# Attention scores as 64-row products of two heads side by side, with small edits at both ends of a hybrid layer on eight cores

## Chip, cores and metric

The kernel runs on the 8 cores of one Trainium2 chip. Each core computes 512 of the 4096 tokens by itself; it also reads the 128 tokens ahead of its own (its halo), and no core waits for another. The metric is the device time of the slowest core in microseconds (us).

## What is computed

One layer: RMS norm of x with a gain, one input projection, two mixers, one output projection, RMS norm and residual. The change touches mainly the scores of mixer B:

```
h = rms_norm(x, pre_g);  proj = h @ w_in
A: u, v = gelu(...);  y_a = u * (causal(w_s) @ layer_norm(v) + b_s) * silu(z_a)
B: 8 query heads of 64 in 2 groups of 4 that share a key head and a value head,
   window 128 over blocks of 128 queries and 256 keys
   logits = q @ k^T * 64**-0.5 + rel_bias[t5_bucket(distance)]      (per head)
   m = max(max(logits), sink);  e = exp(logits - m)
   y_b = e / (sum(e) + exp(sink - m)) @ v * silu(z_b)
y = concat(y_a, y_b) @ w_out;  out = x + rms_norm(y, post_g)
```

## The kernel before, in words

**Products.** Every fp32 operand is split into a high and a low part of type fp32r, and a product is three products: high by high, high by low, low by high (`products`, L443, which issues most of TensorE's work at L447). ScalarE makes the high parts (`copy`, L698), VectorE the low parts by a subtraction. Each matmul comes with a load of its stationary operand (LDWEIGHTS, the rows of engine PEld).

**Stages.** `project_qkv` (L499) runs over eight tiles k of the model dimension and fills seven banks of PSUM with q (head by head pair, transposed) and k, v (token by token). The first two tiles are split finer (`project_early`, L473): the columns of w_in come in three pieces of 128 KB (`PARTS`: heads 0 to 3, heads 4 to 7, k and v; c is 0, 1, 2), so that work can start early. After k = 3, `sum_rel` (L458) makes one row of relative biases for all heads by one product of `rel_wide` and `onehot_r`, which have 64 rows (32 buckets, high and low). After k = 6, `sum_x` (L463) sums squares of x by five products of two columns. Then `project` (L522) runs over four groups of columns (VA, U, ZB, ZA) and four units each, and `project_y` (L644) over nine pieces of the output: two of 512 columns for token blocks 0 to 2, and 512, 256, 256 for block 3 (`OUT_CHUNKS`, L266).

**Order on TensorE.** The attention of four blocks n is laid by hand between the products of the projections: `at(j, step)` puts a step behind product group j. `score(n)` stands at 8 + 22n, `turn_probs` 14 and 17 groups later, `attend` 24 later. All other engines have a program written out call by call, with semaphores between them.

**Scores.** q lies transposed in `q_t`, 64 rows of an even head above 64 rows of an odd one. `stack_q_hi` and `stack_q_lo` (L766, L1082) build for each head a stationary operand of 128 rows, high part on 64 rows and low part on the other 64, with two instructions of 64 partitions each; `k_stack` has the high part of a key group on both halves of the partitions, and the low part likewise. So two products of 128 rows per head (L575) give all four combinations: 16 products of 256 columns for a block. `soft_max` (L1111) waits for `scored` (eight products for a half of the heads), adds `bias`, and takes the maximum against `neg_sink`. `copy_attention` and `leave_attention` (L800, L1153) take the result out of PSUM into `yb_t`.

**Start.** SyncE issues the loads in order: `gain` (128 x 8, L292), the three early pieces of w_in for k = 0 (L298), x tile 1, and so on; ScalarE issues x tile 0. TensorE runs 11 warm-up products on a constant tile (`warm_up`, L451). ScalarE waits for `gain` and x tile 0 and makes the high part of x; VectorE waits for `gain` and then for the first piece of w_in (`split_first`, L981), and the other pieces' high parts are ScalarE's.

**End.** After each output piece ScalarE sums squares (L839) and VectorE multiplies by the post gain (L1221). `finish` (L1235) sums the pieces, makes the reciprocal root in four short instructions, and adds the residual piece by piece (L1256). For the last block that is three additions (512, 256, 256), each followed by a store: the first and third are issued by SyncE (L330), the middle one (`BESIDE`) by ScalarE (L946).

Of the kernel before, what the change touches and what calls it, by code (L numbers as in the profile page):

```python
# [7 lines left out]
F32 = mybir.dt.float32  # L8
# [18 lines left out]
def build(nc, x_t, x_rows, halo_mask, pre_g, w_in, ln_g, ln_b, w_spatial, b_spatial, sinks, rel_bias, w_out,  # L27
# [21 lines left out]
    with ctx:  # L49
# [12 lines left out]
        gain = sb(ctx, "gain", [P, KT])  # L62
        neg_sink = sb(ctx, "neg_sink", [P, H])
        halo_add = sb(ctx, "halo_add", [P, 1])
        bias = sb(ctx, "bias", [P, H, P])
# [35 lines left out]

        o_lo = sb(ctx, "o_lo", [HD, H // 2, 2, P])
        over = ExitStack()
# [38 lines left out]
        onehot = sb(over, "onehot", [2 * BUCKETS, P])  # L142
        onehot_r = sb(over, "onehot_r", [2 * BUCKETS, P], F32R)
        rel_wide = sb(over, "rel_wide", [2 * BUCKETS, P], F32R)
        ones = sb(over, "ones", [P, P], F32R)
# [10 lines left out]
        over.close()  # L156
        q_stack = sb(ctx, "q_stack", [P, H, P], F32R)

# [14 lines left out]

        o_heads = pv[:, :, :].rearrange("p g (a j q) -> p (g a) j q", a=2, j=2)
        proj_b = ctx.enter_context(nc.psum_tensor("proj_b", [P, HALF], F32))
# [43 lines left out]
        var_set, power_set, powers_set = (sem(s) for s in ("var_set", "power_set", "powers_set"))  # L219
        first_bias_set = sem("first_bias_set")  # L220
        v_stepped, v_step_hi, v_step_lo = (sem(s) for s in ("v_stepped", "v_step_hi", "v_step_lo"))
        early_in, early_hi_set, early_lo_set = ([[sem(f"{s}{k}_{c}") for c in range(3)] for k in range(2)]
# [44 lines left out]
        OUT_CHUNKS += [(OWN - 1, 0, HALF), (OWN - 1, HALF, HALF + HALF // 2), (OWN - 1, HALF + HALF // 2, D)]  # L267
        BESIDE = len(OUT_CHUNKS) - 2
        PARTS = [slice(0, 2 * P), slice(2 * P, BW), slice(BW, QKV)]
# [12 lines left out]
        def _(sp):  # L282
# [8 lines left out]

            sp.dma_start(gain[:, :], pre_g).then_inc(gain_in, 16)  # L292
            for k in range(KT):
                if k:
                    sp.dma_start(xt_raw[:, 1, k, :], x_tiles[k]).then_inc(xt_in[k], 16)
                if k < EARLY:
                    for c, cols in enumerate(PARTS):
                        sp.dma_start(wq_raw[:, wq_place(k), 1, cols], wq_rows[k][:, cols]).then_inc(early_in[k][c], 16)  # L298
                else:
                    sp.dma_start(wq_raw[:, wq_place(k), 1, :], wq_rows[k]).then_inc(wq_in[k], 16)  # L300
                if k == 2:
                    for c in range(2):
# [22 lines left out]

            for o, (t, a, e) in enumerate(OUT_CHUNKS):
                if o == BESIDE:
                    continue
                sp.wait_ge(out_set, o + 1)
                sp.dma_start(out[t, :, a:e], xs[:, t % 2, a:e]).then_inc(out_stored[t % 2], 16)  # L330
                if e == D and t + 2 < OWN:
                    sp.wait_ge(out_stored[t % 2], 32)
                    sp.dma_start(xs[:, t % 2, :], x_rows[t + 3]).then_inc(xs_in[t % 2], 16)
            for j in range(2):
                sp.wait_ge(out_stored[j], 16 * len([o for o, c in enumerate(OUT_CHUNKS) if c[0] % 2 == j and o != BESIDE]))
            sp.wait_ge(beside_stored, 16)

        @block.gpsimd
        def _(pool):
# [6 lines left out]
                               pattern=[[1, P]], channel_multiplier=-1).then_inc(keys_set, 1)  # L346

            pool.wait_ge(xt_in[3], 16)
            pool.dma_start(neg_sink[:, :], sinks[0].partition_broadcast(P)).then_inc(sinks_in, 16)
            pool.dma_start(halo_add[:, :], halo_mask).then_inc(halo_in, 16)  # L350
# [88 lines left out]
        def _(pe):  # L439
# [11 lines left out]
            def warm_up():  # L451

                pe.wait_ge(ones_set, 1)
                for _ in range(11):
                    pe.matmul(proj_b[:, :], ones[:, :], ones[:, :].unsqueeze(1).to_broadcast([P, 4, P]),
                              start=True, stop=True)
# [105 lines left out]
            def score(n):  # L562
                if n == 0:

                    pe.wait_ge(q_copied, H // 2)
                else:

                    pe.wait_ge(max_set, n)
                    pe.wait_ge(p_lo_set, 2 * n)
                pe.wait_ge(q_stacked, n + 1)  # L570
                pe.wait_ge(k_stacked, min(n, 1) + 1)
                for h in range(H):
                    for part in range(2):
                        moving = k_stack[:, part * G + h // GH, n:n + 2, :].rearrange("p s k -> p (s k)")
                        last = pe.matmul(wide[:, h // 2, (h % 2) * 2 * P:(h % 2 + 1) * 2 * P], q_stack[:, h, :], moving,  # L575
                                         start=(part == 0), stop=(part == 1))
                    if h % GH == GH - 1:
                        last.then_inc(scored, 1)
# [117 lines left out]
        def _(act):  # L696
# [69 lines left out]
            def stack_q_hi(n):  # L766
                if n == 0:
                    act.wait_ge(q_copied, H // 2)
                else:

                    act.wait_ge(scored, 2 * n)
                for j in range(2):
                    rows = slice(HD * j, HD * j + HD)
                    copy(q_stack[rows, j::2, :], q_t[rows, n, :, :]).then_inc(q_hi_set, 1)

# [168 lines left out]
            t, a, e = OUT_CHUNKS[BESIDE]  # L944
            act.wait_ge(out_set, BESIDE + 1)
# [3 lines left out]
        def _(dve):  # L949
# [31 lines left out]
            def split_first():  # L981
                own, halo = slice(P, TOKENS), slice(0, P)
                dve.wait_ge(early_in[0][0], 16)
                dve.tensor_copy(wq[:, wq_place(0), 0, PARTS[0]], wq_raw[:, wq_place(0), 1, PARTS[0]]).then_inc(early_hi_set[0][0], 1)
                early_lo(0, 0)
                dve.wait_ge(xt_hi_set, 1)
                x_lo(0, own).then_inc(xt_own_lo_set, 1)
# [45 lines left out]
            def split(g, i):  # L1033
                dve.wait_ge(w_hi_set, split_count(g, i))
                dve.tensor_tensor(ring_part(ring, g, i, 1), ring_part(ring_raw, g, i, 1),  # L1035
                                  ring_part(ring, g, i, 0).bitcast(F32), ALU.subtract).then_inc(w_lo_set, 1)

            def spread_rel():

                low = slice(BUCKETS, 2 * BUCKETS)  # L1040
                dve.wait_ge(rel_in, 32)
                link(dve.tensor_copy(rel_parts[:, :], rel[:, :]))
                link(dve.tensor_tensor(rel_parts[low, :], rel[low, :], rel_parts[low, :].bitcast(F32), ALU.subtract))
                dve.wait_ge(onehot_in, 32)
                dve.tensor_copy(rel_wide[:, :].rearrange("b (h r) -> b h r", h=H),
                                rel_parts[:, :].bitcast(F32).unsqueeze(2).to_broadcast([2 * BUCKETS, H, P // H])).then_inc(rel_parts_set, 1)
                dve.tensor_copy(onehot_r[:, :], onehot[:, :]).then_inc(rel_parts_set, 1)

# [104 lines left out]
            def leave_attention(n):  # L1153
                dve.wait_ge(o_lo_copied, n + 1)
                for j in range(2):
                    last = dve.tensor_tensor(yb_t[HD * j:HD * j + HD, n, :, :], o_heads[0:HD, :, j, :], o_lo[:, :, j, :],
                                             ALU.add)
                last.then_inc(o_read, 1)
# [100 lines left out]
            dve.wait_ge(gain_in, 16)  # L1259
            split_first()  # L1260
# [11 lines left out]
            dve.wait_ge(sinks_in, 16)  # L1272
            link(dve.tensor_scalar(neg_sink[:, :], neg_sink[:, :], -1.0, None, ALU.mult))
            for i in range(PAIRS - 1):
# [133 lines left out]
```

## Time and profile before

| what | value |
|---|---|
| median of the runs (us) | 208.46 |
| runs (us) | 208.1, 208.46, 228.78 |
| profiled execution: its own time / span of its slowest core (us) | 209.15 / 206.9 |
| spans of the eight cores (us) | 205.0 to 206.9 |
| mean granted TensorE clock of the cores | 0.992 to 0.996 |
| PE busy | 198.7 us, 96% of the span, 1010 products |
| DVE, ACT, POOL busy | 144.7, 116.2, 46.5 us |
| DMA | 25.78 MB, mean 125 GB/s |

The profile is of one execution on core 1, the slowest. Its own time is 2.25 us over the span (what lies around the program) and 0.7 us over the median. A matmul is pipelined: its row says how long it took from start to end, while the next starts earlier, so the cost of one in a row of many is the distance between starts.

### The profile page before, as it was taken

To read this page: it belongs to the slowest core of one execution; us is meant where nothing else is said; L and a number is where in the kernel's file an instruction comes from. 1 tells how busy PE (TensorE), PEld (TensorE's weight loads), DVE (VectorE), ACT (ScalarE), POOL (GpSimd) and SP (SyncE) were. 2 spreads that over 40 slices of the span, in tenths; PEclk is the share of its full clock that TensorE was granted. 3 is DMA by queue.
4 is the path that set the end of the run, shared out by engine and by line. 5 is a ranking of instruction groups with operands and counts; after the bars stand their busy time and mean duration, and the time that the engine had idled before them with its cause. 6 is when DMAs were issued, how large, how long until landed. Compare 5 with 4: busy or idle time off the path is not lost.

```text
span 206.9 us, 2749 instructions; the slowest of 8 cores (205.0 to 206.9 us)
## 1 busy us (share of the span) xinstructions
PE 198.7 (96%) x1010; PEld 166.8 (81%) x1010; DVE 144.7 (70%) x250; ACT 116.2 (56%) x218; POOL 46.5 (22%) x44
## 2 busy tenths in 40 slices
PE   7899999999999999999999999999999999999970
PEld 6599888988888878888888888788888788888860
DVE  0678398999988998697599979849624835452423
ACT  4368374738999459935995774395305561411120
POOL 1003000005900900402039926666000000000000
PEclk9999999999999999999999999999999999999996
DMA  5999798296050860000852205891058202323203
GB/s 107 272 286 295 232 306 286 55 276 207 2 105 6 218 182 0 0 3 13 209 183 51 55 2 104 204 235 68 0 78 226 101 3 101 101 101 105 101 0 101
DMA packets 14428, 25.78 MB, mean 125 GB/s; under 512 B 1408, under 2 KB 4544, under 8 KB 14416
## 3 DMA queue, kind: packets, MB, share of 16 engines
q1 hardware_dynamic: 13840, 24.55, 42.9%
q0 software_dynamic: 288, 0.60, 1.7%
q10 hardware_dynamic: 288, 0.46, 0.7%
q8 instruction: 8, 0.13, 0.2%
q14 instruction: 4, 0.03, 0.1%
HBM read 22.99 MB, written 2.62 MB: 124 GB/s over the span
## 4 chain that ended last, share of the span: by engine, by line
PE 93%; DMA 3%; DVE 1%; SPq 0%; issue 0%; ACT 0%; DVEq 0%
PE wide L447 21%; PE proj_a L447 21%; PE proj_b L447 21%; PE wide L511 6%; PE wide L575 4%; PE pv L613 4%; PE pv L514 3%; DMA wq_raw<-in_w_in 3%; PE proj_a L511 2%; PE wide L514 2%; PE wide L491 2%; PE wide L441 2%; PE pv L447 1%; PE pv L441 1%; PE pv L495 1%; PE wide L495 1%
## 5 line engine op out<-in xcount | busy, mean ns | idle before, releaser
L447 PE MATMUL wide<-ring,yt 128*128 128x512 f32 (+1 forms) x216 | 44.7, 367 | 0.0
L447 PEld LDWEIGHTS wide<-ring,yt 128*128 128x128 f32 x216 | 37.2, 189 | 6.8 <-DVE ring L1035 0.3
L447 PE MATMUL proj_b<-ring,xt 128*128 128x512 f32 x144 | 35.6, 394 | 0.0
L1035 DVE TENSOR_TENSOR ring<-ring_raw,ring 128x1024 fp32r<-128x1024 f32 x24 | 29.8, 1260 | 8.1 <-ACT ring L698 7.9
L447 PE MATMUL proj_a<-ring,xt 128*128 128x512 f32 x144 | 35.2, 393 | 0.0
L447 PEld LDWEIGHTS proj_a<-ring,xt 128*128 128x128 f32 x144 | 26.6, 188 | 5.4
L447 PEld LDWEIGHTS proj_b<-ring,xt 128*128 128x128 f32 x144 | 26.5, 188 | 5.3
L698 ACT ACTIVATE ring<-ring_raw 128x1024 fp32r<-128x1024 f32 x24 | 24.4, 1051 | 7.9 <-DMA ring_raw<-in_w_out 7.8
L372 POOL TENSOR_SCALAR_AFFINE_SELECT probs_t<-probs_t 128x512 fp32r<-128x512 f32 x16 | 14.6, 931 | 38.5 <-ACT probs_t L698 35.1
L839 ACT ACTIVATE squares_out<-wide 128x512 f32<-128x512 f32 (+1 forms) x9 | 4.9, 548 | 27.1 <-PE wide L447 27.1
L511 PE MATMUL wide<-xt,wq 128*128 128x512 f32 x54 | 15.3, 392 | 0.0
L1221 DVE TENSOR_TENSOR y_gained<-wide,post_gain 128x512 f32<-128x512 f32 (+1 forms) x9 | 5.6, 626 | 11.3 <-ACT squares_out L839 11.2
L447 PE MATMUL proj_a<-xt,ring 128*128 128x512 f32 x48 | 12.7, 396 | 0.0
L790 ACT ACTIVATE probs<-probs,row 128x128 f32<-128x128 f32 x32 | 12.4, 387 | 0.0
L698 ACT ACTIVATE wq<-wq_raw 128x768 fp32r<-128x768 f32 (+1 forms) x11 | 7.0, 651 | 8.7 <-DMA wq_raw<-in_w_in 8.7
L447 PE MATMUL proj_b<-xt,ring 128*128 128x512 f32 x48 | 11.8, 394 | 0.0
L514 PE MATMUL pv<-wq,xt 128*128 128x256 f32 x54 | 11.5, 281 | 0.0
L511 PEld LDWEIGHTS wide<-xt,wq 128*128 128x128 f32 x54 | 10.2, 189 | 1.6
L447 PEld LDWEIGHTS proj_b<-xt,ring 128*128 128x128 f32 x48 | 8.9, 188 | 1.8
L514 PE MATMUL wide<-wq,xt 128*128 128x256 f32 x36 | 10.1, 280 | 0.0
L447 PEld LDWEIGHTS proj_a<-xt,ring 128*128 128x128 f32 x48 | 8.5, 188 | 1.5
L1008 DVE TENSOR_TENSOR wq<-wq_raw,wq 128x768 fp32r<-128x768 f32 x6 | 5.8, 958 | 5.5 <-ACT wq L698 5.3
(155 smaller groups left out, 338.9 us busy)
## 6 DMA issues: line engine op xcount, KB each, us to landing
ring_raw<-in_w_in SPq DMA_DIRECT2D x16, 512.0 KB, 7.2
ring_raw<-in_w_out SPq DMA_DIRECT2D x8, 512.0 KB, 6.4
wq_raw<-in_w_in SPq DMA_DIRECT2D x6, 384.0 KB, 11.7
xt_raw<-in_x_turned SPq DMA_DIRECT2D x7, 320.0 KB, 9.0
xs<-in_x_rows SPq DMA_DIRECT2D x4, 512.0 KB, 5.4
out<-xs SPq DMA_DIRECT2D x7, 256.0 KB, 2.7
wq_raw<-in_w_in SPq DMA_DIRECT2D x6, 128.0 KB, 6.3
ws_raw<-in_w_spatial SPq DMA_DIRECT2D x1, 512.0 KB, 15.2
```

The lines of the kernel that those rows point to most:

```text
L372: pool.affine_select(out=probs_t[:, 1, part, heads, :], in_=probs_t[:, 0, part, heads, :].bitcast(F32), compare_op=ALU.is_ge, fill=0.0, ba ...
L441: return pe.transpose(target, source, ident[:, :])
L447: ins = pe.matmul(target, stationary(part), moving(w), start=(first and part == 0 and w == 0), stop=(last and part == 1))
L511: pe.matmul(q_banks[j], wq[:, wq_place(k), w, j * P:(j + 1) * P], xt[:, part, k, P:TOKENS], start=False, stop=stop)
L514: last = pe.matmul(kv_banks[slot], xt[:, part, k, token_slice(slot)], wq[:, wq_place(k), w, BW:QKV], start=False, stop=stop and slot >= 2)
L575: last = pe.matmul(wide[:, h // 2, (h % 2) * 2 * P:(h % 2 + 1) * 2 * P], q_stack[:, h, :], moving, start=(part == 0), stop=(part == 1))
L613: last = pe.matmul(pv[0:(2 - part) * HD, g, :], values, probs_t[:, s, part, GH * g:GH * g + GH, :].rearrange("p h q -> p (h q)"), start=(j ...
L698: return act.activation(target, source, ACTF.Copy, scale=scale)
L790: last = act.activation(probs[:, h, :], probs[:, h, :], ACTF.Exp, bias=neg_max[:, h:h + 1], accum_out=row_sum[:, h:h + 1])
L1008: dve.tensor_tensor(wq[:, wq_place(k), 1, :], wq_raw[:, wq_place(k), 1, :], wq[:, wq_place(k), 0, :].bitcast(F32), ALU.subtract).then_inc( ...
L1035: dve.tensor_tensor(ring_part(ring, g, i, 1), ring_part(ring_raw, g, i, 1), ring_part(ring, g, i, 0).bitcast(F32), ALU.subtract).then_inc( ...
L1221: dve.tensor_tensor(y_gained[:, t % 2, a:e], wide[:, o % 4, 0:e - a], post_gain[:, a:e], ALU.mult).then_inc(y_gained_set, 1)
```

## The change

Scores: `q_stack` holds high parts and low parts of a pair of heads separately, and a score is three products of 64 rows; the even head uses rows 0 to 63, the odd one rows 64 to 127, one behind the other, into two different banks. Per block that is 24 products of 64 rows in place of 16 of 128. Low by low is left out. The split of q is one instruction of 128 partitions on ScalarE and one on VectorE, in place of two each. The heads change places inside `probs` and the bias (within a group of four: even ones first), so `rel_parts` and `neg_sink` are written in that order by two strided instructions each in place of one, and the two additions of `leave_attention` read and write with other strides.

First loads: `gain` is issued behind the first piece of w_in; VectorE waits for it after its first two instructions; warm-up products 11 to 9. Position product: `rel_wide` and `onehot_r` have 128 rows, the lower 64 zeroed by two new GpSimd memsets. End: two additions of 512 columns and two stores of 256 KB for the last block; the last is ScalarE's. The output products, their squares and their gains stay in nine pieces.

```diff
-        o_lo = sb(ctx, "o_lo", [HD, H // 2, 2, P])
+        o_lo = sb(ctx, "o_lo", [HD, G, 2, 2 * P])
-        onehot_r = sb(over, "onehot_r", [2 * BUCKETS, P], F32R)
-        rel_wide = sb(over, "rel_wide", [2 * BUCKETS, P], F32R)
+        onehot_r = sb(over, "onehot_r", [P, P], F32R)
+        rel_wide = sb(over, "rel_wide", [P, P], F32R)
-        q_stack = sb(ctx, "q_stack", [P, H, P], F32R)
+        q_stack = sb(ctx, "q_stack", [P, 2, H // 2, P], F32R)
-        o_heads = pv[:, :, :].rearrange("p g (a j q) -> p (g a) j q", a=2, j=2)
+        o_heads = pv[:, :, :].rearrange("p g (j c) -> p g j c", j=2)
-        BESIDE = len(OUT_CHUNKS) - 2
+        STORES = [(t, a, a + HALF) for t in range(OWN) for a in (0, HALF)]
+        BESIDE = len(STORES) - 1
...
-            sp.dma_start(gain[:, :], pre_g).then_inc(gain_in, 16)
...
                     for c, cols in enumerate(PARTS):
                         sp.dma_start(wq_raw[:, wq_place(k), 1, cols], wq_rows[k][:, cols]).then_inc(early_in[k][c], 16)
+                        if k == c == 0:
+                            sp.dma_start(gain[:, :], pre_g).then_inc(gain_in, 16)
...
+            pool.memset(rel_wide[:, :].bitcast(F32), 0.0).then_inc(below_set, 1)
+            pool.memset(onehot_r[:, :].bitcast(F32), 0.0).then_inc(below_set, 1)
...
-                for _ in range(11):
+                for _ in range(9):
...
-                for h in range(H):
-                    for part in range(2):
-                        moving = k_stack[:, part * G + h // GH, n:n + 2, :].rearrange("p s k -> p (s k)")
-                        last = pe.matmul(wide[:, h // 2, (h % 2) * 2 * P:(h % 2 + 1) * 2 * P], q_stack[:, h, :], moving,
-                                         start=(part == 0), stop=(part == 1))
-                    if h % GH == GH - 1:
+                for pair in range(H // 2):
+                    g, half = pair // 2, pair % 2
+                    for q_part, k_part in ((0, 0), (0, 1), (1, 0)):
+                        for j in range(2):
+                            rows = slice(HD * j, HD * j + HD)
+                            moving = k_stack[rows, k_part * G + g, n:n + 2, :].rearrange("p s k -> p (s k)")
+                            last = pe.matmul(wide[:, 2 * g + j, half * 2 * P:(half + 1) * 2 * P],
+                                             q_stack[rows, q_part, pair, :], moving,
+                                             start=(q_part == k_part), stop=(q_part == 1))
+                    if half == 1:
                         last.then_inc(scored, 1)
...
-                for j in range(2):
-                    rows = slice(HD * j, HD * j + HD)
-                    copy(q_stack[rows, j::2, :], q_t[rows, n, :, :]).then_inc(q_hi_set, 1)
+                copy(q_stack[:, 0, :, :], q_t[:, n, :, :]).then_inc(q_hi_set, 1)
...
-                for j in range(2):
-                    rows, other = slice(HD * j, HD * j + HD), slice(HD * (1 - j), HD * (1 - j) + HD)
-                    dve.wait_ge(q_hi_set, 2 * n + 1 + j)
-                    last = dve.tensor_tensor(q_stack[other, j::2, :], q_t[rows, n, :, :],
-                                             q_stack[rows, j::2, :].bitcast(F32), ALU.subtract)
-                last.then_inc(q_stacked, 1)
+                dve.wait_ge(q_hi_set, n + 1)
+                dve.tensor_tensor(q_stack[:, 1, :, :], q_t[:, n, :, :], q_stack[:, 0, :, :].bitcast(F32),
+                                  ALU.subtract).then_inc(q_stacked, 1)
...
-                pieces = [(o, a, e) for o, (block, a, e) in enumerate(OUT_CHUNKS) if block == t]
-                last = pieces[-1][0]
+                last = max(o for o, c in enumerate(OUT_CHUNKS) if c[0] == t)
...
-                for o, a, e in pieces:
+                for a, e in ((0, HALF), (HALF, D)):
```

## Rows read from the trace of the kernel before

**Rows 1.** The page: busy time and share of engines; the granted TensorE clock in slices
```profile
PE 198.7 (96%) x1010; PEld 166.8 (81%) x1010; DVE 144.7 (70%) x250; ACT 116.2 (56%) x218; POOL 46.5 (22%) x44
...
PEclk9999999999999999999999999999999999999996
```

**Rows 2.** The waits: engine, what waited, releaser, us in total, times, longest
```profile
PE wide L491 <- ACT wq L698: 0.3, 1, 0.3
```

**Rows 3.** The page: chain that ended last, by engine
```profile
PE 93%; DMA 3%; DVE 1%; SPq 0%; issue 0%; ACT 0%; DVEq 0%
```

**Rows 4.** Timeline of PE, first score block: start, length, engine, line, count
```profile
51.11 2.07 PE L575 MATMUL wide<-k_stack,q_stack 128*128 128x256 f32 x16
53.01 0.86 PE L447 MATMUL proj_a<-ring,xt 128*128 128x512 f32 x3
```

**Rows 5.** Timeline of PE around the position product, the only one of 64 rows
```profile
25.05 0.28 PE L514 MATMUL pv<-wq,xt 128*128 128x256 f32 x1
25.26 0.32 PE L461 MATMUL proj_b<-onehot_r,rel_wide 64*128 64x128 f32 x1
25.52 0.50 PE L511 MATMUL proj_a<-xt,wq 128*128 128x512 f32 x1
25.85 0.86 PE L511 MATMUL wide<-xt,wq 128*128 128x512 f32 x3
```

**Rows 6.** Timeline of PEld (weight loads) around five products of two columns
```profile
39.13 0.64 PEld L469 LDWEIGHTS proj_b<-ones,x_sum_parts 128*128 128x128 f32 x5
39.69 0.19 PEld L511 LDWEIGHTS proj_a<-xt,wq 128*128 128x128 f32 x1
```

**Rows 7.** Timeline of PE, attention of block 0: 128 and 64 output rows
```profile
72.76 0.63 PE L613 MATMUL pv<-probs_t,v_prev 128*128 128x512 f32 x2
73.22 0.62 PE L613 MATMUL pv<-probs_t,v_step 128*64 128x512 f32 x2
```

**Rows 8.** Timeline of all engines, start of core 1
```profile
1.05 4.85 PE L455 MATMUL proj_b<-ones 128*128 128x512 f32 x11 [1.05 <-POOL ones L340]
...
3.88 0.72 ACT L698 ACTIVATE xt<-xt_raw,gain 128x512 fp32r<-128x512 f32 x1 [1.14 <-DMA xt_raw<-in_x_turned]
...
5.76 0.29 DVE L984 CAST wq<-wq_raw 128x256 fp32r<-128x256 f32 x1 [5.76 <-DMA wq_raw<-in_w_in]
...
6.20 0.47 PE L491 MATMUL proj_a<-xt,wq 128*128 128x512 f32 x1 [0.30 <-DVE wq L984]
...
7.57 0.40 PE L491 MATMUL wide<-xt,wq 128*128 128x512 f32 x1
7.75 0.75 ACT L698 ACTIVATE wq<-wq_raw 128x256 fp32r<-128x256 f32 x2 [3.15 <-DMA wq_raw<-in_w_in]
...
8.30 1.62 PE L491 MATMUL wide<-xt,wq 128*128 128x512 f32 x6 [0.34 <-ACT wq L698]
```

**Rows 9.** Timeline of PE, start of core 2
```profile
1.05 5.06 PE L455 MATMUL proj_b<-ones 128*128 128x512 f32 x11 [1.05 <-POOL ones L340]
5.92 0.62 PE L491 MATMUL proj_a<-xt,wq 128*128 128x512 f32 x1
6.34 0.43 PE L491 MATMUL wide<-xt,wq 128*128 128x512 f32 x1
```

**Rows 10.** The tile gain: time of its load from issue to landing
```profile
DMA to landing us min/median/max: 2.6/2.6/2.6
```

**Rows 11.** Timeline of all engines, the end
```profile
202.05 1.54 DVE L1256 SCALAR_TENSOR_TENSOR xs<-y_gained,small,xs 128x512 f32<-128x512 f32 x3
202.84 1.12 SPq L330 DMA_DIRECT2D out<-xs  x2
203.24 0.35 ACTq L946 DMA_DIRECT2D out<-xs  x1
```

**Rows 12.** Groups by line and form: DVE's additions of 512 and 256 columns
```profile
L1256 DVE SCALAR_TENSOR_TENSOR xs<-y_gained,small,xs 128x512 f32<-128x512 f32 x7 | 5.0, 749 | 0.1
L1256 DVE SCALAR_TENSOR_TENSOR xs<-y_gained,small,xs 128x256 f32<-128x256 f32 x2 | 0.9, 480 | 0.0
```

More of the change, by code:

```diff
@@ L63, in build @@
         neg_sink = sb(ctx, "neg_sink", [P, H])
+        sink_row = sb(ctx, "sink_row", [P, H])
         halo_add = sb(ctx, "halo_add", [P, 1])
@@ L220, in build @@
         first_bias_set = sem("first_bias_set")
+        below_set = sem("below_set")
         v_stepped, v_step_hi, v_step_lo = (sem(s) for s in ("v_stepped", "v_step_hi", "v_step_lo"))
@@ L324, in _ @@
                         sp.dma_start(xs[:, t, :], x_rows[t + 1]).then_inc(xs_in[t], 16)
-            for o, (t, a, e) in enumerate(OUT_CHUNKS):
+            for o, (t, a, e) in enumerate(STORES):
                 if o == BESIDE:
@@ L334, in _ @@
             for j in range(2):
-                sp.wait_ge(out_stored[j], 16 * len([o for o, c in enumerate(OUT_CHUNKS) if c[0] % 2 == j and o != BESIDE]))
+                sp.wait_ge(out_stored[j], 16 * len([o for o, c in enumerate(STORES) if c[0] % 2 == j and o != BESIDE]))
             sp.wait_ge(beside_stored, 16)
@@ L346, in _ @@
                                pattern=[[1, P]], channel_multiplier=-1).then_inc(keys_set, 1)
+            pool.memset(rel_wide[:, :].bitcast(F32), 0.0).then_inc(below_set, 1)
+            pool.memset(onehot_r[:, :].bitcast(F32), 0.0).then_inc(below_set, 1)
             pool.wait_ge(xt_in[3], 16)
-            pool.dma_start(neg_sink[:, :], sinks[0].partition_broadcast(P)).then_inc(sinks_in, 16)
+            pool.dma_start(sink_row[:, :], sinks[0].partition_broadcast(P)).then_inc(sinks_in, 16)
             pool.dma_start(halo_add[:, :], halo_mask).then_inc(halo_in, 16)
@@ L943, in _ @@
                     turned_hi(t + 2, 0)
-            t, a, e = OUT_CHUNKS[BESIDE]
+            t, a, e = STORES[BESIDE]
             act.wait_ge(out_set, BESIDE + 1)
@@ L985, in split_first @@
                 early_lo(0, 0)
+                dve.wait_ge(gain_in, 16)
                 dve.wait_ge(xt_hi_set, 1)
@@ L1036, in split, with paired, parity @@
                                   ring_part(ring, g, i, 0).bitcast(F32), ALU.subtract).then_inc(w_lo_set, 1)
+            def paired(tile):
+                return tile[:, :].rearrange("p (g j i) -> p g j i", g=G, j=2)
+            def parity(tile):
+                return tile[:, :].rearrange("p (g i j) -> p g i j", g=G, j=2)
             def spread_rel():
@@ L1041, in spread_rel @@
                 dve.wait_ge(rel_in, 32)
-                link(dve.tensor_copy(rel_parts[:, :], rel[:, :]))
-                link(dve.tensor_tensor(rel_parts[low, :], rel[low, :], rel_parts[low, :].bitcast(F32), ALU.subtract))
+                for j in range(2):
+                    last = dve.tensor_copy(paired(rel_parts)[:, :, j, :], parity(rel)[:, :, :, j])
+                link(last)
+                for j in range(2):
+                    last = dve.tensor_tensor(paired(rel_parts)[low, :, j, :], parity(rel)[low, :, :, j],
+                                             paired(rel_parts)[low, :, j, :].bitcast(F32), ALU.subtract)
+                link(last)
                 dve.wait_ge(onehot_in, 32)
-                dve.tensor_copy(rel_wide[:, :].rearrange("b (h r) -> b h r", h=H),
+                dve.wait_ge(below_set, 2)
+                dve.tensor_copy(rel_wide[0:2 * BUCKETS, :].rearrange("b (h r) -> b h r", h=H),
                                 rel_parts[:, :].bitcast(F32).unsqueeze(2).to_broadcast([2 * BUCKETS, H, P // H])).then_inc(rel_parts_set, 1)
-                dve.tensor_copy(onehot_r[:, :], onehot[:, :]).then_inc(rel_parts_set, 1)
+                dve.tensor_copy(onehot_r[0:2 * BUCKETS, :], onehot[:, :]).then_inc(rel_parts_set, 1)
             def copy_rel():
@@ L1155, in leave_attention @@
                 for j in range(2):
-                    last = dve.tensor_tensor(yb_t[HD * j:HD * j + HD, n, :, :], o_heads[0:HD, :, j, :], o_lo[:, :, j, :],
-                                             ALU.add)
+                    last = dve.tensor_tensor(yb_t[HD * j:HD * j + HD, n, :, :].rearrange("p (g a) q -> p g (a q)", g=G),
+                                             o_heads[0:HD, :, j, :], o_lo[:, :, j, :], ALU.add)
                 last.then_inc(o_read, 1)
@@ L1254, in finish @@
                 dve.wait_ge(y_gained_set, last + 1)
-                for o, a, e in pieces:
+                for a, e in ((0, HALF), (HALF, D)):
                     dve.scalar_tensor_tensor(out=xs[:, t % 2, a:e], in0=y_gained[:, t % 2, a:e], scalar=rstd_y,
                                              in1=xs[:, t % 2, a:e], op0=ALU.mult, op1=ALU.add).then_inc(out_set, 1)
-            dve.wait_ge(gain_in, 16)
             split_first()
@@ L1272, in _ @@
             dve.wait_ge(sinks_in, 16)
-            link(dve.tensor_scalar(neg_sink[:, :], neg_sink[:, :], -1.0, None, ALU.mult))
+            for j in range(2):
+                last = dve.tensor_scalar(paired(neg_sink)[:, :, j, :], parity(sink_row)[:, :, :, j], -1.0, None, ALU.mult)
+            link(last)
             for i in range(PAIRS - 1):
```

## The prediction

> **What bounds the kernel now.** I read the page first: PE is busy 96% of the span and no other engine over 70% [rows 1]. A busy share alone can mislead, since rows of matmuls overlap, so the second view was the chain that ended last: 93% of it is PE [rows 3]. The third was the waits: once the real products run, the longest wait that PE has on ACT is 0.3 us, at the second piece of w_in [rows 2]. So from about 8.3 us to 200 us TensorE runs product behind product. The time is when its first products can run, plus the sum of the distances between its products, plus the end. Work taken from ACT, DVE or POOL gains nothing in between; a microsecond more or less of TensorE is a microsecond of the time.
>
> Two prices of TensorE are needed. A product of 256 columns and 128 rows: sixteen of them last from 51.11 to 53.01 [rows 4], 1.90 us, 0.119 each. The smallest distance between two weight loads: with only two columns moving, five loads last from 39.13 to 39.69 [rows 6], 0.112 us each. So a product of 256 columns sits just above what its own weight load costs, and one of fewer columns is bound by the load. That load is the heart of the change: it needs fewer columns streamed, but 24 loads a block in place of 16.
>
> **The scores.** Before, a block costs 1.90 us. After, it has 12 pairs of products. The two of a pair use other rows of the array and other banks. What they cost together is not in the trace, as no product there runs beside another. The ends: if stream and load of the two lie side by side, a pair costs one slot, 12 x 0.119 = 1.43 us. If everything takes turns, the loads alone give 24 x 0.112 = 2.69 us, the streams 24 x 0.119 = 2.86. I take the first end, because both operands, both halves of the array and both banks are apart, and the program puts the two of a pair directly behind each other; this is a judgement, and it is the largest open term of the sum.
>
> On top comes the price of going to 64 rows and back. One place shows it: the position product, 64 rows and 128 columns [rows 5]. From the product ahead of it (25.05) to the second one behind it (25.85) are 0.80 us. Without the change of shape that would be 0.12 (256 columns), 0.11 (a product of 128 columns, bound by its load) and 0.23 (512 columns), 0.46 in all. So in and out cost 0.34 us: the next weight load begins only when the stream before is over, where in the rest of the trace it is under way while the product before it streams. Behind a product of 128 columns 0.05 of that was already paid as load time (0.11 against 0.06 of streaming); behind one of 256 it is not, so I take 0.39 us for each score block. Below, it may be nothing: the attention changes between 128 and 64 output columns in the array at the plain distance of 0.23 us a product (72.76 to 73.22 for two) [rows 7]. That is another kind of change, of columns and not of rows, so I keep the price that the 64-row product shows.
>
> A block then costs 1.43 + 0.39 = 1.82, 0.08 less than now; four blocks, 0.3 us less. With the loads in turn it is 2.69 + 0.39 = 3.08, 1.18 more, and four blocks 4.7 us more. With side by side and a free change of shape it is 1.43, and four blocks 1.9 us less.
>
> A rule to weigh here. The rows show that a weight load runs beside a product that uses the same 128 rows, since 0.119 us holds both [rows 4]. The Trainium skill ("TensorE: Matmul & The Clock Gate", Part 3) says that loads overlap products in flight only when their row groups differ. In the full array the trace disagrees; if it held for the 64-row halves, the next load of a half would wait for that half's product. "TensorEngine Tiling (Array Packing)" says that a change of tiling mode drains the engine, and by the trace this holds for the rows (the 0.34 us) and does not show for the columns.
>
> **Behind the scores.** One instruction of 128 partitions on ACT and one on DVE per block in place of two each, q ready a little earlier. Neither engine is what TensorE waits for [rows 2], so this gains nothing; were the cover gone, it would gain, not cost. `scored` comes with the 12th of 24 products; what is queued behind it on DVE is `soft_max`, whose results TensorE takes 14 groups later. If the block becomes 1.2 us longer, so does everything behind it, by the same amount and once. The new strides of `leave_attention` and the additional small instructions for `rel_parts` and `neg_sink` lie on DVE, under TensorE's 96% [rows 1].
>
> **The position product.** With 128 rows it costs its load, so the 0.34 us of going in and out are gone. The bounds are 0 and 0.34; I take -0.3 us, as the row is of this very product. The zeroing is two memsets on POOL, which is idle at the start; the product comes at 25 us.
>
> **The start.** Now the first w_in piece is what DVE waits for until 5.76, its high part is done at 6.05, and the first product starts at 6.20 [rows 8]. x tile 0 is on the chip at 3.88. The gain vector's load takes 2.6 us from issue to landing [rows 10], and the piece stands behind it in SyncE's queue; moved ahead of it the piece is issued one slot, about 0.45 us, earlier. Yet on core 1 the six products of that piece end at 7.8 and TensorE waits until 8.30 for the second piece, which lands at 7.75 [rows 8]. Ahead of the second piece stand the same two loads as before, in the other order, so it does not move. On the core that sets the time the gain is therefore nothing if the second piece stays as late, and up to 0.5 us if it comes earlier. On core 2 the eleven warm-up products run until about 5.9, and its first real products follow at once [rows 9]; nine end 0.85 us earlier, so there is a gain there, but this core is not the last. Against it: the gain vector now lands perhaps at 4.0 to 5.0, later than x tile 0 on core 1 (3.88), and ACT's 0.72 us for x come behind it [rows 8]; up to 0.3 us can be lost if that passes the piece. I take -0.2 us, from +0.3 to -0.5.
>
> The clock belongs to the start. Warm-up products are 0.42 us apart (on core 2 from 5.92 to 6.34 still) for 512 columns, which is the level of 1.2 GHz; later ones are 0.23 apart, the level of 2.4 GHz, and the slices show it granted in full [rows 1, 9]. With two products fewer, TensorE may be idle for some tenths of a microsecond before the first real ones. I leave it at nothing in the sum and take the case as a rival.
>
> **The end.** The last additions now cost 1.54 us from 202.05 [rows 11], of 749 and twice 480 ns [rows 12]. Two of 512, each starting some 0.08 before the other ends, last 2 x 0.75 - 0.08 = 1.42, so 0.1 us less. But the last store is 256 KB in place of 128 KB, and comes from ScalarE. Its data are ready 0.1 earlier and it has twice the bytes to move; 0.1 earlier to 0.3 later. I take -0.1 for the additions and nothing for the store.
>
> **The sum.** -0.3 (scores) - 0.3 (position product) - 0.2 (start) - 0.1 (end) = -0.9 us. The profiled execution took 209.15, 206.9 of it the span, and would take 208.2; the median of the runs is 0.7 below the profiled one, 208.46, so 207.5 us.
>
> **Rivals.** First, the halves do not help each other: the weight loads of the two halves take turns, or the next load of a half waits for its own product. Its place is the four score blocks. Price 24 x 0.112 + 0.39 - 1.90 = +1.18 us a block (waiting for the own product gives 12 x (0.112 + 0.119) + 0.39 - 1.90 = +1.26), 4.7 in all; with the other terms (-0.6) the time is 208.46 + 4.1 = 212.6 us. It decides as soon as a pair costs more than 0.126 us, since then 12 pairs and 0.39 pass the 1.90 of now. For it: the load costs 0.112 even when almost nothing streams [rows 6], so it looks like one resource. Against it: a load of 64 rows reads other partitions than its neighbour. 24%.
>
> Second, side by side and the change of shape hidden as in the attention [rows 7]: -1.9 - 0.6, 206.0 us. Against it stands the row of the only 64-row product. 10%.
>
> Third, the start loses: the high clock comes later on the core that is last, and some ten products of 512 columns cost 0.42 in place of 0.23. That is +1.9, with +0.3 for a late gain vector in place of -0.2: 207.5 + 2.4 = 209.9 us. For it: on core 2 products are still at the low level at 6.34 [rows 9]. Against it: TensorE still has nine products and then real ones with a short gap. 8%.
>
> **How the numbers follow.** The forecast has 58%. The range takes in the second rival and nearly all of the first: 205.8 to 212.7 us. A change of 2% (4.2 us), about what a measurement of this kernel can tell from none, would need 204.3 or 212.6. Slower by over 2% has half of the first rival and a rest for worse (each change of half draining the array): 14%. Faster by over 2% has 2%; within 2% 84%.
>
> **What would show it.** Right: score blocks of 24 products that take about 1.8 us, in the chain at four places; starts of the two of a pair nearly together; a position product of 128*128 and 0.46 us from the product ahead to the second one behind; first product before 6.0 on most cores, the second piece's landing unchanged; the last addition ending 0.1 us earlier behind the last product. Wrong: a block of 3.0 us or more with starts evenly 0.11 apart (first rival); 1.5 us (second); first products 0.42 apart for longer than now (third); or a wait of PE in the middle of the span, which would mean that ACT or DVE has become what it waits for.

## The result, and the profile after

The changed kernel is slower: ratio to the kernel before 1.0053, interval 1.0037 to 1.0068, some 1.1 us. Executions in which a die ran at a lowered clock are left out of all ratios here, and of their core spans only those at the full clock are counted; the median over all 15 executions, 210.28 us, is raised by them. The profiled execution took 208.42 us, 0.7 less than the one before, so one profile alone would have given the wrong answer. The view of the cores says more:

```profile
core 3: 205.0 us, clock 0.997
...
core 5: 206.2 us, clock 0.995
```

Seven cores took 204.0 to 205.0 us, where the eight of the kernel before took 205.0 to 206.9; core 5 took 206.2, and the slowest core is the time. Over all executions 23 of 100 core spans are 206.5 us or more (called long below), up to 208.0, against a median of 204.9. Of the kernel before 10 in 100 are (718 spans, up to 207.7, median 205.7); that share was 6 in one of its four series and 14 in two others, so small differences in it mean little. The change makes the usual core faster and gives a few cores of most executions a loss of about 2 us.

What that loss is stands in the timeline of PE on core 5 (start, length, line, count):

```profile
1.05 4.21 PE L462 MATMUL proj_b<-ones 128*128 128x512 f32 x9 [1.05 <-POOL ones L344]
6.20 0.79 PE L498 MATMUL proj_a<-xt,wq 128*128 128x512 f32 x1 [0.94 <-ACT xt L709]
6.79 0.63 PE L498 MATMUL wide<-xt,wq 128*128 128x512 f32 x1
7.22 0.63 PE L498 MATMUL proj_a<-xt,wq 128*128 128x512 f32 x1
...
8.50 2.30 PE L498 MATMUL wide<-xt,wq 128*128 128x512 f32 x7
```

From the second on the real products start 0.43 us apart, the level of 1.2 GHz; the clock record of this core begins with the high level at 9.64 us. On core 4, with the first real product at 5.54, they are 0.24 apart from the second on. What costs is the late clock, and hardly the late start: core 3 of the same execution starts later still.

```profile
6.30 0.50 PE L498 MATMUL proj_a<-xt,wq 128*128 128x512 f32 x1 [1.04 <-ACT xt L709]
6.64 0.40 PE L498 MATMUL wide<-xt,wq 128*128 128x512 f32 x1
```

Its next product comes 0.23 us behind, its clock record begins with the high level at 5.87, and its span is 205.0 us. Core 7 is alike: first real product at 6.48, high level at 5.93, span 204.9.

What held the first one on core 5 is seen in two lines of the timeline of all its engines:

```profile
4.79 0.29 DVE L993 CAST wq<-wq_raw 128x256 fp32r<-128x256 f32 x1 [4.79 <-DMA wq_raw<-in_w_in]
...
5.43 0.72 ACT L709 ACTIVATE xt<-xt_raw,gain 128x512 fp32r<-128x512 f32 x1 [2.69 <-DMA gain<-in_pre_norm_g]
```

The view of the tile `gain` on the same core has the vector's time from issue to landing:

```profile
DMA to landing us min/median/max: 4.2/4.2/4.2
```

The first piece of weights is there at 4.79 (5.76 on core 1 before), but now ACT waits for the gain vector until 5.43 (on core 1 before it began at 3.88) [rows 8, 10]. All eight cores wait for the vector now, until 4.6 to 5.7 us. Even so the first real product comes a little earlier than before, at 5.87 us against 6.01 on average of the eight.

The other three edits did what they were to do. The scores, in the chain:

```profile
51.14 0.68 PE proj_a L454 x3
51.82 1.63 PE wide L585 x24
53.45 2.95 PE proj_a L454 x12
```

This stretch lasts 5.26 us; the same one before, with 16 products in 1.90, took 5.35 (50.58 to 55.93). So 24 products and the way in cost 1.63 and the way out is in the 2.95 (2.75 before), 0.09 us less for this block [rows 4]. From the start of the last product ahead of a block to that of the third one behind it are 2.51 to 2.53 us in all four blocks of all eight cores, and 2.60 to 2.62 in the profile of before. The two halves do run side by side: 24 loads in turn would have taken 2.69. The position product:

```profile
25.93 0.28 PE L521 MATMUL pv<-wq,xt 128*128 128x256 f32 x1
26.05 0.22 PE L468 MATMUL proj_b<-onehot_r,rel_wide 128*128 128x128 f32 x1
...
26.41 0.87 PE L518 MATMUL wide<-xt,wq 128*128 128x512 f32 x3
```

0.48 us from 25.93 to 26.41, 0.80 before [rows 5]: 0.32 gone. And the end:

```profile
202.21 1.42 DVE L1274 SCALAR_TENSOR_TENSOR xs<-y_gained,small,xs 128x512 f32<-128x512 f32 x2
202.99 0.33 SPq L334 DMA_DIRECT2D out<-xs  x1
203.66 0.35 ACTq L955 DMA_DIRECT2D out<-xs  x1
```

The additions take 1.42 in place of 1.54 [rows 11], as forecast, but from the start of the last product to the end it is 6.0 us on average of the eight cores (5.9 to 6.2), where it was 6.7 (6.1 to 7.0).

### The profile page after: what moved, and what is told of

The parts are those of the page before. It is cut to its first block, busy times and chain, and to the rows that moved or that the text cites. A ratio compares the mean times of both kernels' runs of the same rounds, so it can differ in the third digit from the quotient of the medians.

```text
span 206.2 us, 2804 instructions; the slowest of 8 cores (204.0 to 206.2 us)
## 1 busy us (share of the span) xinstructions
PE 198.6 (96%) x1040; PEld 165.5 (80%) x1040; DVE 142.3 (69%) x248; ACT 112.9 (55%) x214; POOL 46.2 (22%) x46
## 3 DMA queue, kind: packets, MB, share of 16 engines
HBM read 22.99 MB, written 2.62 MB: 124 GB/s over the span
## 4 chain that ended last, share of the span: by engine, by line
PE 94%; DMA 2%; DVE 1%; ACT 0%; issue 0%; DVEq 0%; SPq 0%
PE proj_a L454 22%; PE proj_b L454 21%; PE wide L454 21%; PE wide L518 6%; PE pv L624 4%; PE wide L585 3%; PE pv L521 3%; PE wide L498 2%; PE proj_a L518 2%; PE wide L521 2%; DMA gain<-in_pre_norm_g 2%; PE wide L448 2%; PE pv L454 1%; PE pv L448 1%; PE proj_a L498 1%; PE pv L502 1%
## 5 line engine op out<-in xcount | busy, mean ns | idle before, releaser
L521 PEld LDWEIGHTS pv<-wq,xt 128*128 128x128 f32 x54 | 8.9, 188 | 0.8
L709 ACT ACTIVATE xt<-xt_raw,gain 128x640 fp32r<-128x640 f32 (+1 forms) x8 | 6.5, 810 | 5.1 <-DMA gain<-in_pre_norm_g 2.7
```

The source lines that it names most:

```text
L521: last = pe.matmul(kv_banks[slot], xt[:, part, k, token_slice(slot)], wq[:, wq_place(k), w, BW:QKV], start=False, stop=stop and slot >= 2)
L709: return act.activation(target, source, ACTF.Copy, scale=scale)
```

## The experiments

The theory: fewer warm-up products and the late gain vector leave TensorE idle just ahead of its real work, on some cores the high clock then comes some 3 us later, and the slowest core is often one of these. Rivals: the late vector itself is what costs, by the late start; or the scores cost something that the profile hides.

**Back to 11 warm-up products**, the rest of the change as it is.

```diff
-                for _ in range(9):
+                for _ in range(11):
```

> The changed kernel with 11 warm-up products in place of 9. Clock theory: the two warm-up products fewer leave TensorE idle before the first real one, and on some core of each execution the high clock then comes only at about 9.6 us. With 11 no core has it later than 6.7 us, all spans are 204 to 205.3 us, and the time is about 1.5 to 2 us below the changed kernel, 207.0 us, a ratio of 0.994 to the kernel before. Rival (the gain vector lands late and holds the start): spans spread to 206 and more as now, ratio 1.003 to 1.005.

Measured 1.0005 (0.9986 to 1.0023); long spans fell from 23 to 9 in 100. Against 1.0053 that is most of the loss, yet 0.994 was expected. In its profile no clock is late, and the spans still reach 206.0 us: 204 to 205.3 was expected.

**9 warm-up products in the kernel before.**

```diff
-                for _ in range(11):
+                for _ in range(9):
```

> The kernel before with 9 warm-up products and nothing else changed. Clock theory: at least one core of each execution gets the high clock about 3.4 us later, some ten products of 512 columns cost 0.43 in place of 0.23 us, and the time is 1 to 2 us above, 209.2 to 210.2, ratio 1.005 to 1.010. Rival: the warm-up only fills time in which TensorE waits anyway; ratio 1.000, or a little below since core 2 starts 0.5 us earlier.

Measured 1.0026 (1.0008 to 1.0043), half of the low end of what was expected. In its profile one core has its rise at 10.35 us and, at 207.2 us, the longest span; 19 in 100 spans are long, 6 in 100 of the kernel before in the same series. Fewer warm-up products cost without any other edit, so the late vector is not needed for a loss; that it adds to one is not excluded here.

**Scores alone** in the kernel before: the hunks on `q_stack`, `score`, `o_heads`, `rel_parts` and `neg_sink`.

> The kernel before with the 64-row scores and their order of heads alone. By the two traces a block goes from 2.37 to 2.29 us between the last product ahead and the second one behind, four times: -0.3 us, ratio 0.998 to 0.999. Rival (64-row products disturb what follows, or the order of heads costs DVE time that TensorE waits for): ratio 1.000 or above.

Measured 1.0010 (0.9999 to 1.0021). The stretch of a block is 0.1 us shorter here too, yet the time is not, and 17 in 100 spans are long, 6 in 100 of the kernel before in the same series. No core of its profile has a late clock, so long spans have other causes too: four of the eight lose 0.4 to 0.8 us at about 162 us, waiting for the second half of w_out. So this run spoke for its rival, and the question went to the pair at the end.

**End alone** in the kernel before: two additions and two stores.

> The kernel before with two last additions and two stores alone. The traces show 6.8 us from the last product to the end before and 5.9 after: if that is this edit, -0.9 us, 207.4, ratio 0.996. My prediction's value for it was -0.1 us (ratio 0.9995), which holds if the shorter end of the changed kernel is chance.

Measured 0.9988 (0.9974 to 1.0002). From the last product to the end the cores take 6.1 us on average. The direction is right; the interval holds both a half of the 0.9 us and nearly nothing.

**13 warm-up products.**

```diff
-                for _ in range(9):
+                for _ in range(13):
```

> The changed kernel with 13 warm-up products. Of its undisturbed cores over all runs 23 in 100 had spans of 206.5 us or more with 9 warm-up products and 9 in 100 with 11, while the median core was 204.9 and 205.1. Clock theory: with 13 TensorE is not idle ahead of the first real product on any core, the long spans vanish (under 3 in 100), the median core stays near 205.3, and the slowest core of an execution is at 205.8: 208.0 us, ratio 0.998. Rival (the long spans have another cause, such as late loads): their share stays at 9 or more in 100, and the ratio is 1.000 or above, since two warm-up products more also stand ahead of the first real one.

No ratio came of it. Of its 30 core spans that can be compared one is long, median 205.2. This agrees with the clock theory and settles little.

**The gain vector first again**, with 11 warm-up products.

```diff
+            sp.dma_start(gain[:, :], pre_g).then_inc(gain_in, 16)
...
-                        if k == c == 0:
-                            sp.dma_start(gain[:, :], pre_g).then_inc(gain_in, 16)
...
-                for _ in range(9):
+                for _ in range(11):
```

> The changed kernel with 11 warm-up products and the gain vector's load first, as before. In the changed kernel's profile ScalarE waits until 5.43 us for the gain vector, which lands 4.2 us after its issue; first in the queue it took 2.6. Theory: behind the first piece the vector holds the start, so with it first the first product depends on the piece alone, comes at 5.9 to 6.2 on more cores, the gap behind the warm-up shrinks and long spans are rarer than 9 in 100; ratio 0.996 to 0.999, below the run with 11 warm-up products and the other order. Rival: the order pays, since the first piece comes earlier; ratio 1.001 or more.

Measured 0.9981 (0.9954 to 1.0007), 5 in 100 long spans.

**The gain vector in ScalarE's queue**, behind x tile 0, with 11 warm-up products.

```diff
-                        if k == c == 0:
-                            sp.dma_start(gain[:, :], pre_g).then_inc(gain_in, 16)
...
-                for _ in range(9):
+                for _ in range(11):
...
             act.dma_start(xt_raw[:, 1, 0, :], x_tiles[0]).then_inc(xt_in[0], 16)
+            act.dma_start(gain[:, :], pre_g).then_inc(gain_in, 16)
```

> The changed kernel with 11 warm-up products and the gain vector issued by ScalarE behind x tile 0, so that SyncE's queue begins with the weights. Theory: both the first piece and the vector land at 4.8 to 5.0, the second piece no longer stands behind 128 small packets, and first products come at the end of the warm-up, 5.9; median core 204.7, long spans under 5 in 100, ratio 0.995. Rival: the small packets share the same 16 engines whatever the queue, and nothing changes against the run with the vector in SyncE's queue (1.0005).

Both expectations were wrong, and it is the most telling run. It gave no ratio, but two executions that can be compared, at 209.6 and 209.7 us, and 41 in 100 spans were long. On core 1 ACT waits for the vector until 6.93, the first real product comes at 7.70, and the windows show what the clock did (stretch, its length, busy time of PE, PEld, DVE, ACT, POOL, granted clock, DMA share, GB/s):

```profile
5.30:7.50 2.20, 0.00 (x0) 0.00 (x0) 0.56 (x2) 0.57 (x1) 0.00 (x0) 1.00 0.83 196
7.60:10.90 3.30, 3.20 (x8) 2.55 (x9) 3.11 (x8) 2.44 (x8) 0.00 (x0) 0.50 0.96 289
11.00:14.00 3.00, 3.00 (x22) 2.79 (x21) 2.21 (x5) 2.17 (x3) 0.00 (x0) 1.00 0.89 266
```

The clock had been high while TensorE was idle (2.58 us from the last warm-up product to the first real one), fell at 7.56 us as the real work came, and was back only at 11.0. Three cores of this profile show it.

**Heads in turn**: in each pair three products of the upper half, then three of the lower.

```diff
-                    for q_part, k_part in ((0, 0), (0, 1), (1, 0)):
-                        for j in range(2):
+                    for j in range(2):
+                        for q_part, k_part in ((0, 0), (0, 1), (1, 0)):
```

> The changed kernel with the six products of a pair of heads ordered head by head: three of the upper half, then three of the lower. If halves run side by side only when their products stand next to each other in the program, overlap is left only where one head's last product meets the other's first: 4 slots of 0.119 us for six products in place of 3 at best, 5 or 6 if not even that; a block takes 1.9 to 2.9 us in place of 1.43 of products, 0.5 to 1.4 more, four times. If the engine reorders freely, the block stays as it is.

The block stays as it is: 24 products between 49.75 and 51.37 in PE's timeline on core 5.

```profile
49.75 1.69 PE L585 MATMUL wide<-k_stack,q_stack 64*128 64x256 f32 x24
51.37 0.50 PE L454 MATMUL proj_a<-ring,xt 128*128 128x512 f32 x1
```

So the halves overlap without standing next to each other in the program. The starts come in twelve pairs, 0.01 us apart within a pair and some 0.12 from pair to pair, as with the heads interleaved. In strict program order two products could start together only where one head's last meets the other's first, which makes some 16 steps or 1.9 us by the 0.119 of a step. The records do not name the half that a product belongs to, so which one ran when is not shown.

**Vector first, 13 warm-up products**, and **vector first, 9**: the edits above with other numbers.

> The changed kernel with 13 warm-up products and the gain vector's load first. In the profiles so far every core whose high clock came late (at 9.5 us or more, or fell back) had been idle 0.8 us or longer between the last warm-up product and the first real one; of the cores with less, none was late. Clock theory: 13 products end at 6.8 us at the low clock, idle times are under 0.5 us, and no undisturbed core has a span of 206.5 us or more except by late weight loads (under 4 in 100); ratio 0.997, as the first real product can be held up to 0.5 us by the warm-up. Rival: warm-up beyond 11 only delays; ratio at or above that of 11 with the vector first (0.998).

Measured 0.9975 (0.9958 to 0.9992): in its profile no idle time over 0.5 us ahead of the first real product and no late clock; 4 in 100 long spans. Its first products come 0.7 us later on average than with 11 and the vector first (6.44 against 5.74), so the two products more delay the start, and no gain over 11 shows.

> The changed kernel with 9 warm-up products and the gain vector's load first: the order undone alone. With the other order ScalarE waited up to 5.4 us for the vector and idle times were 0.3 to 1.4 us (mean 0.9). Order theory: idle times shrink to a mean of 0.6 us, long spans (206.5 us or more) fall from 23 to about 15 in 100, ratio 1.002 against 1.005 of the changed kernel. Rival (the order is harmless, the number of warm-up products alone matters): ratio stays at 1.004 to 1.006.

Measured 0.9993 (0.9977 to 1.0008) with 8 in 100 long spans, against 1.0053 and 23 of the changed kernel, which differs by the order alone. So the order is a part of the loss, against what the rival said, and undoing either edit of the start takes most of the loss away. The idle times in its one profile, though, are 1.2 us on average and not 0.6, with three late cores, on which ScalarE had x ready by 4.7 us and the first weights came only at 5.7 to 5.8, and one execution says little of a mean.

**All but the scores**: old scores, the other edits as in the run with the vector first and 11.

> The kernel before with everything that was good elsewhere: 128-row position product, two additions and two stores at the end, 11 warm-up products, vector first, but the old scores of 16 products of 128 rows. Against the same kernel with the new scores (0.998, median core 205.1) the four blocks cost 0.3 us more: median core 205.4, ratio 0.999. Rival (the new scores cost as much elsewhere as they give): median core 205.1 or less.

Measured 0.9969 (0.9956 to 0.9982), median core 205.2, against 0.9981 and 205.1 with the new scores, on another chip. 0.999 and 205.4 were expected, so the new scores were still to be shown.

**Both last stores by SyncE.**

> The changed kernel (11 warm-up products, vector first) with both last stores issued by SyncE. Over the profiles the time from the start of the last product to the end was 6.6 us on average with three stores and 6.0 to 6.1 with two. If the number of stores in one queue behind each other is what costs, the second store now waits in SyncE's queue and the end takes 6.3 to 6.6 us on most cores; if the saving is the fewer additions and fewer stores alone, it stays at 6.0 to 6.1.

The end took 6.2 us on average (5.9 to 6.5). The kernels with one last store on each queue gave 5.9 to 6.3, so this tells nothing apart.

**6 warm-up products**: a larger dose.

> The changed kernel with 6 warm-up products: a larger dose of the suspected cause. They end at 3.6 us at the low clock, so TensorE is idle for 2 us or more ahead of the first real product. Clock theory: on at least four of the eight cores the lasting high clock comes at 9 us or later, and their spans are 206.3 us or more. Rival (how long TensorE was idle does not matter): two or three late cores of eight, as with 9.

All eight cores are late, at 9.2 to 12.3 us, with spans of 206.3 to 208.6, and the execution took 210.78 us. PE's timeline on core 5:

```profile
1.05 2.93 PE L462 MATMUL proj_b<-ones 128*128 128x512 f32 x6 [1.05 <-POOL ones L344]
6.30 0.80 PE L498 MATMUL proj_a<-xt,wq 128*128 128x512 f32 x1 [2.33 <-ACT xt L709]
```

Over the 17 profiles, before and after included, that is 136 cores, sorted by how long TensorE stood idle between the end of the warm-up (last start and its 0.43 or 0.23 us) and the first real product:

| idle (us) | cores | lasting high clock at 9 us or later |
|---|---|---|
| under 0.8 | 93 | 0 |
| 0.8 to 2.0 | 34 | 10 |
| 2.0 or more | 9 | 9 |

All others had it by 7.2 us. In the changed kernel 4 of 8 cores were idle 0.8 us or more, before 2 of 8; of these 4 one had the late clock in the profiled execution. So the idle time does not decide alone which core is late.

**New and old scores side by side** on one chip, both with 11 warm-up products, the vector first, the 128-row position product and the new end.

> 11 warm-up products, vector first, 128-row position product, two last additions, and the new scores; beside the same with the old scores on the same chip. Product theory: the four blocks give 0.3 us, median core span 0.2 to 0.3 us below the one with old scores, ratio to the kernel before 0.998 to 0.996 and below the other's by 0.001. Rival: in the earlier runs (0.9981 against 0.9969) the slowest core gained nothing from the new scores, since late loads of w_out held single cores by up to 1.2 us; then this ratio is again at or above the other's, with more spans of 206 us or more.

> The same kernel with the old scores (16 products of 128 rows a block). Product theory: ratio above the one with new scores by 0.001, about 0.998. Rival: at 0.997, equal or below it, with under 6 in 100 core spans of 206 us or more.

Measured 0.9956 (0.9940 to 0.9972) with the new ones and 0.9971 (0.9956 to 0.9987) with the old; median core 204.9 and 205.2; none of 48 and of 64 spans reached 206.5. This is what the product theory asked for, though the intervals overlap. These are the same two kernels as the one with the vector first and 11 warm-up products (0.9981) and the one without the new scores (0.9969), which stood the other way round. So the median core is shorter with the new scores both times, by 0.1 and 0.3 us, and a gain in the time itself is not shown.

Late loads of w_out come with either. The longest wait for one, on core 2 of the side-by-side run with the new scores, stands in PE's timeline (in brackets the idle time and who ended it):

```profile
156.62 4.01 PE L453 MATMUL wide<-ring,yt 128*128 128x512 f32 x17
161.68 3.62 PE L453 MATMUL wide<-ring,yt 128*128 128x512 f32 x13 [1.05 <-DVE ring L1044]
```

Behind DVE stands ACT, and behind ACT the load. By the distances between the starts of the products from 155 to 168 us this core lost 1.6 us, most cores nothing. In the 15 profiles whose eight cores can all be compared, 14 of 80 cores with the new scores lost 0.5 us or more there, and 2 of 40 with the old ones. That points to the new scores as a cause, and would explain why the time gained less than the products, but so few cores do not settle it.

## Why the prediction was wrong

The time was inside the range, but it went up where I forecast down.

- *What bounds the kernel*: TensorE's products in a row, on every core. Right for each core, and incomplete: the time is the slowest of eight, and I worked out core 1 of one execution. Rows of all cores' first microseconds were there to be read.
- *The start*: the step that failed. I took -0.2 us and left the clock "at nothing in the sum". The two edits of the start together cost the slowest core 1.5 to 2 us: 1.0053 with both, 1.0005 with 11 warm-up products, 0.9993 with the vector first, 0.9981 and 0.9956 with both undone, on several chips. With both undone the time is 0.4 to 0.9 us under the kernel before, where the other three terms were forecast at -0.7 together. The third rival had the mechanism (late clock, +1.9 us, late vector) and the direction, with 1.4 us more than the kernel before where 1.1 was measured, and I gave it 8%, because "TensorE still has nine products and then real ones with a short gap". The gap was 1.14 us on the slowest core, and over 0.8 on half of them. My own estimate had the vector landing at up to 5.0 us and the warm-up ending at 5.1; I used the first against ACT's chain only and did not subtract the second. The vector was waited for until 4.6 to 5.7.
- *The scores*: the halves side by side, and 0.39 us for going to 64 rows and back. Right for the block: 0.09 us less for the 0.08 forecast. The first rival is out. What it gives in the time is not shown: 1.0010 alone, and the two pairs of runs with and without it point opposite ways. The Trainium skill ("TensorE: Matmul & The Clock Gate", Part 3) has matmuls strictly in program order; with heads in turn the block kept its twelve steps where that order would make some 16, and as far as the records go the measurement decides.
- *The position product*: -0.3 forecast, -0.32 measured.
- *The end*: perhaps mis-sized. The additions gave the 0.1 us, but the whole gave more in the profiles, some 0.5: 6.6 us from the last product to the end on average over the three kernels with three stores (6.7, 6.3, 6.7), 5.9 to 6.3 in those with two. In the time the edit alone gave 0.9988, 0.25 us, with an interval that also holds the 0.1. I had set the store at nothing. The third store's packets run behind the first one's, in the same queue; that this is the cause was argued only, and the run with both stores on SyncE did not show it.

## What to carry to other kernels

Where several cores decide together, a change at the start is judged by the worst of them: read every core's first microseconds, and how long TensorE is idle between warm-up and real work on each, before a warm-up product is taken out. A small load that a first instruction needs is not small in a queue: put it first, since that instruction and all that depend on it wait for it. And 64-row products of two heads are worth having only where the way in and out (0.39 us) is less than what they save; here 24 products for 16 saved 0.09 us of 1.90.

## What the runs showed of the hardware

- Weight loads of the two 64-row halves run at the same time: 24 loads and 24 products of 256 columns in 1.63 us with the way in, though a full load costs 0.112 us by itself. They overlap even when three of one half stand ahead of three of the other in the program.
- Going from 128 to 64 rows and back cost 0.34 us around a product of 128 columns; with 128 rows 0.32 of it was gone. Between 128 and 64 output columns nothing shows: products stay 0.23 us apart.
- The high clock is not kept by having been reached: on three cores that stood without a product for 2.0 to 2.6 us it fell back, at 7.4 to 8.0 us, and 0.50 was granted until 10.8 to 11.4 while real work ran.
- A 4 KB vector in 128 rows took 2.5 to 3.5 us from issue to landing on the eight cores when it was first in the queue, 3.3 to 4.4 behind 128 KB of weights, and 3.8 to 5.7 behind the first x tile in ScalarE's queue.
